# A two-layer encoder trunk on one core: first panel in quarters, norm vectors loaded later, scaling of X moved to DVE, taps moved ahead of a rest, row sums in fp32r

## The chip, the core and the metric

One NeuronCore of a Trainium2 chip runs the whole program. The metric is the device time of one execution in microseconds. The kernel before was run three times; a profile of one further execution gives the trace that is read here.

## What is computed

Two post-norm layers over 256 tokens of 1024 channels, in float32:

```python
# layer 0                                # layer 1
mix = windowed_gqa(x, w_qkv, sink, w_o)  # conformer_conv(x, pw1, dw (31 taps), norm, pw2)
x = layer_norm(ALPHA * x + mix, ln_mix_g, ln_mix_b)
ffn = swiglu(x, w_gate, w_up, w_down)    # moe_swiglu: top 2 of 8 experts, each a SwiGLU
x = layer_norm(ALPHA * x + ffn, ln_ffn_g, ln_ffn_b)

def conformer_conv(x, ...):
    a, g = split(x @ pw1_w + pw1_b)
    h = depthwise_conv31(a * sigmoid(g)) + dw_b
    return silu(layer_norm(h)) @ pw2_w + pw2_b
```

The hidden width of both SwiGLU kinds is 3584. All weights are float32 in HBM, about 440 MB with the eight experts, and each is read once.

## The kernel before, in words

The code is written by hand for five engines, each with its own instruction list, and they meet only at semaphores; nothing is scheduled by a planner. The weights come in **panels** of 128 partitions by 2048 floats (1 MB). SP's queue loads each panel into one of 7 buffers `raw`. ACT rounds it to fp32r (`round_panel`, into `w_hi`, 3 buffers), DVE forms what the rounding left (`rest_panel`: `w_lo = raw - w_hi`), and TensorE (PE) multiplies in three passes, hi by hi, lo by hi and hi by lo (`three_passes`). The activations are split the same way (`round_xT` on ACT, `rest_xT` on DVE, into `xT_hi` and `xT_lo`). Semaphore `hi_ready` counts rounded panels, `lo_ready` panels with a rest, `panel_used` panels that PE is done with; ACT may round panel n when panel n-3 is used, and SP may load panel n when the rest of panel n-7 is made. Each engine works through its list in order.

Panels are numbered through the program: 6 for QKV (`N_QKV`), 4 for the attention's output (`N_WO`), 42 for the dense SwiGLU, 8 for the first pointwise layer of the convolution module (`N_PW1`), 4 for the second (`N_PW2`), and 42 for each expert (`N_MOE`).

**Start.** SP loads the identity, X in two halves, the first two QKV panels, constants and the other QKV panels. POOL's queue loads the attention sinks and, through `load_norm(0, ...)`, two vectors spread over 128 partitions into `ln_gb`, which the first LayerNorm reads. PE transposes X, ACT and DVE split it, then ACT and DVE split panel 0 and PE starts on it. Later DVE makes the rotary terms (`rope_terms`) of each half of a QKV column block and POOL adds them (`rope_added`), two of them ahead of DVE's next pair.

**Convolution layer.** After the LayerNorm of layer 0 PE runs the 8 pointwise panels; ACT makes sigmoids after panels 2 and 6 (counted from `N_PW1`), DVE gates (`gated`), and the 31 taps are done in two ways: DVE does the first two of 8 channel tiles with one multiply-add per tap and tile (`convolve`), PE does the other six as matmuls against matrices that POOL builds (`tap_matrices`, a ring of 4, six in all) from rows of `glu` that SP and ACT copy (`shift`). POOL also scales X by ALPHA and adds the bias `pw2_b` for the residual; `x_scaled` counts that, and the last shifts wait for it, since they overwrite `pw2_b`.

**Routing.** PE makes the router's logits, DVE the top two, 8 one-hot matrices `pick` and the numbers `row_of`. PE sums `pick` times `row_of` (`row_sums(e)`: 4 matmuls of 128x128 by 2 columns), which gives the rows that POOL gathers for each expert. Experts 0 to 3 are summed, then PE waits for the rows of expert 0 and transposes them, then experts 4 to 7. After that a loop over the experts runs to the end.

## Time and profile before

| | us |
|---|---|
| median of 3 runs | 1682.22 (1681.4 to 1683.9) |
| the profiled execution | 1683.21 |
| its span from first to last instruction | 1681.4 |

The trace counts microseconds from the first instruction. The loop over the experts takes from 538 us to 1650 us of the span, the dense layer from 132 us to 370 us. An engine's list is in order, so a row's idle time "before" names what its next instruction waited for. In the rows, L1091 to L1093 are the three passes, L516 is `round_panel`, L721 is `rest_panel`; a duration of a matmul reaches over the start of the next, and the distance of two starts is what one costs.

### The profile page before, as it was taken

What the parts mean: (1) busy time and instruction counts of PE and PEld (TensorE: products, weight loads), DVE (VectorE), ACT (ScalarE), POOL (GpSimd) and SP (SyncE); (2) the same over time, 40 slices, a digit from 0 to 9 for tenths busy, and PEclk for the clock granted to TensorE, in tenths of its full rate; (3) what the DMA queues carried; (4) which work ended last, traced back from release to release, by engine and by line L of the source; (5) the groups of instructions that cost most, each with busy time, mean ns of one, the idle gap of its engine ahead of it and who ended that gap; (6) DMA issues with size and microseconds to landing.
All of it is one profiled execution on the core that took longest, in us unless ns stands there. A gap on an engine that the chain in (4) does not pass through costs nothing.

```text
span 1681.4 us, 20048 instructions
## 1 busy us (share of the span) xinstructions
PE 1576.1 (94%) x7485; PEld 1275.8 (76%) x7486; DVE 1179.2 (70%) x905; ACT 920.8 (55%) x703; POOL 137.5 (8%) x104
## 2 busy tenths in 40 slices
PE   6788999998878999999997999999999999999993
PEld 5567888878657888888886888888887887887882
DVE  3675454557764888444443888888888888888886
ACT  3544433333232776334333777777777777777772
POOL 0103000004402001000000001001001001001000
PEclk9899999998995999999998999999999999999996
DMA  9336555543533999555554999999999999999991
GB/s 294 99 126 193 187 188 193 182 151 133 165 113 104 347 364 344 192 188 176 185 180 160 331 364 353 380 364 348 380 369 347 375 362 357 378 360 360 372 348 76
DMA packets 190528, 440.86 MB, mean 262 GB/s; under 512 B 11796, under 2 KB 15053, under 8 KB 190480
## 3 DMA queue, kind: packets, MB, share of 16 engines
q1 hardware_dynamic: 182272, 428.79, 72.2%
q0 software_dynamic: 6928, 10.24, 1.8%
q10 hardware_dynamic: 1280, 1.16, 0.3%
q8 instruction: 34, 0.56, 0.1%
q14 instruction: 14, 0.11, 0.0%
HBM read 439.76 MB, written 10.49 MB: 268 GB/s over the span
## 4 chain that ended last, share of the span: by engine, by line
PE 88%; DVE 6%; ACT 1%; issue 1%; POOL 1%; DMA 1%; ACTq 0%; SPq 0%; DVEq 0%; POOLq 0%
PE psum L1091 28%; PE psum L1093 27%; PE psum L1092 27%; PE psum L1260 2%; DVE w_lo L721 2%; POOL tap_mats L447 1%; ACT w_hi L516 1%; PE psum L1454 1%; DMA raw<-in_attn_w_qkv_dram 1%; PE psum L1394 1%; PE psum L1332 1%; DVE probs L767 1%; DVE row_max L772 1%; DVE stats L817 1%; DVE X L831 0%
## 5 line engine op out<-in xcount | busy, mean ns | idle before, releaser
L721 DVE TENSOR_TENSOR w_lo<-raw,w_hi 128x2048 fp32r<-128x2048 f32 x402 | 929.6, 2318 | 330.3 <-ACT w_hi L516 326.1
L516 ACT ACTIVATE w_hi<-raw 128x2048 fp32r<-128x2048 f32 x402 | 768.7, 1915 | 369.9 <-PE psum L1093 338.0
L1091 PE MATMUL psum<-w_hi,xg_hi 128*128 128x512 f32 x1008 | 405.7, 402 | 9.1 <-issue 8.7
L1093 PE MATMUL psum<-w_hi,xg_lo 128*128 128x512 f32 x1008 | 400.7, 398 | 0.0
L1092 PE MATMUL psum<-w_lo,xg_hi 128*128 128x512 f32 x1008 | 398.5, 395 | 0.0
L1091 PE MATMUL psum<-w_hi,hT_hi 128*128 128x512 f32 x616 | 244.8, 397 | 4.8 <-DVE hT_lo L859 4.8
L1093 PE MATMUL psum<-w_hi,hT_lo 128*128 128x512 f32 x616 | 244.2, 396 | 0.0
L1092 PE MATMUL psum<-w_lo,hT_hi 128*128 128x512 f32 x616 | 243.9, 396 | 0.0
L1091 PEld LDWEIGHTS psum<-w_hi,xg_hi 128*128 128x128 f32 x1008 | 190.4, 189 | 57.5 <-issue 10.9
L1093 PEld LDWEIGHTS psum<-w_hi,xg_lo 128*128 128x128 f32 x1008 | 190.1, 189 | 46.4
L1092 PEld LDWEIGHTS psum<-w_lo,xg_hi 128*128 128x128 f32 x1008 | 190.6, 189 | 44.3
L1091 PE MATMUL psum<-w_hi,xT_hi 128*128 128x512 f32 x336 | 134.4, 400 | 13.2 <-DVE w_lo L721 8.2
L1091 PEld LDWEIGHTS psum<-w_hi,hT_hi 128*128 128x128 f32 x616 | 116.0, 188 | 33.0 <-issue 2.7
L1093 PEld LDWEIGHTS psum<-w_hi,hT_lo 128*128 128x128 f32 x616 | 116.1, 188 | 28.1
L1092 PEld LDWEIGHTS psum<-w_lo,hT_hi 128*128 128x128 f32 x616 | 116.1, 188 | 28.1
L1092 PE MATMUL psum<-w_lo,xT_hi 128*128 128x512 f32 x336 | 133.1, 396 | 0.0
L1093 PE MATMUL psum<-w_hi,xT_lo 128*128 128x512 f32 x336 | 133.0, 396 | 0.0
L583 ACT ACTIVATE hT_hi<-psum 128x512 fp32r<-128x512 f32 (+1 forms) x63 | 43.8, 695 | 134.6 <-PE psum L1260 134.6
L493 POOL DMA_INDIRECT y_rows<-ye,row_at x16 | 24.7, 1542 | 1039.7 <-DVE ye L909 1037.2
L604 ACT ACTIVATE h_silu<-psum 128x512 f32<-128x512 f32 (+1 forms) x63 | 43.7, 694 | 87.6 <-PE psum L1093 87.6
L859 DVE TENSOR_TENSOR hT_lo<-psum,hT_hi 128x512 fp32r<-128x512 f32 (+1 forms) x63 | 50.6, 803 | 50.9 <-ACT hT_hi L583 50.9
L1091 PEld LDWEIGHTS psum<-w_hi,xT_hi 128*128 128x128 f32 x336 | 64.7, 192 | 27.9 <-issue 8.6
(172 smaller groups left out, 1021.8 us busy)
## 6 DMA issues: line engine op xcount, KB each, us to landing
raw<-in_moe_w_gate_dram SPq DMA_DIRECT2D x114, 1024.0 KB, 6.2
raw<-in_moe_w_up_dram SPq DMA_DIRECT2D x112, 1024.0 KB, 6.1
raw<-in_moe_w_down_dram SPq DMA_DIRECT2D x112, 1024.0 KB, 6.0
raw<-in_ffn_w_gate_dram SPq DMA_DIRECT2D x14, 1024.0 KB, 5.1
raw<-in_ffn_w_up_dram SPq DMA_DIRECT2D x14, 1024.0 KB, 5.0
raw<-in_ffn_w_down_dram SPq DMA_DIRECT2D x14, 1024.0 KB, 4.9
raw<-in_conv_pw_w_dram SPq DMA_DIRECT2D x12, 1024.0 KB, 5.0
raw<-in_attn_w_qkv_dram SPq DMA_DIRECT2D x6, 1024.0 KB, 16.0
```

Of the source, the lines that this page charges most:

```text
L447: nc.gpsimd.tensor_tensor(tap_mats[:, at:at + D].rearrange("p (a c) -> p a c", c=QUAD), quads, own, ALU.mult).then_inc(tap_mat_ready, 1)
L493: pool.indirect_dma_start(y_rows[:, :], bass.IndirectOffsetOnAxis(row_at[:, e, st, 1:2], 0), ye[:, st, :], None, bounds_check=2 * T - 1, o ...
L516: nc.scalar.activation(w_hi[:, n0 % SPLIT, :], raw[:, n0 % RAW, :], ACT.Copy).then_inc(hi_ready, 1)
L583: nc.scalar.activation(hT_hi[:, t0:t0 + nt].rearrange("p t k n -> p t (k n)"), psum[:, 2:2 + nt, :], ACT.Copy).then_inc(hT_hi_ready, 1)
L604: nc.scalar.activation(h_silu[:, 0:nt, :], psum[:, 0:nt, :], ACT.Silu).then_inc(silu_done, 1)
L721: nc.vector.tensor_tensor(w_lo[:, n0 % SPLIT, :], raw[:, n0 % RAW, :], w_hi[:, n0 % SPLIT, :].bitcast(fp32), ALU.subtract).then_inc(lo_rea ...
L767: nc.vector.scalar_tensor_tensor(probs[:, k, 2 * b:2 * b + 2, :].rearrange("p q t -> p (q t)"), bank(2 * (s % 2) + b), HD ** -0.5, mask[:, ...
L859: nc.vector.tensor_tensor(flat(hT_lo), psum[:, 2:2 + nt, :], flat(hT_hi).bitcast(fp32), ALU.subtract).then_inc(hT_lo_ready, 1)
L1091: nc.tensor.matmul(o, st[0], mv[0], start=start, stop=False)
L1092: nc.tensor.matmul(o, st[0], mv[1], start=False, stop=False)
L1093: return nc.tensor.matmul(o, st[1], mv[0], start=False, stop=stop)
L1260: last = nc.tensor.transpose(bank(ub[tt], kk * P, kk * P + P), h[:, tt, kk * P:kk * P + P], ident)
```

## The change

Five edits. (1) Panel 0 is loaded, rounded, split and multiplied in four quarters of 128x512, each with its own semaphores (`quarter_in`, `quarter_hi`, `quarter_lo`); PE takes one quarter for both token tiles, then the next. (2) `load_norm(0, ...)` moves from the head of POOL's list to behind a wait for the first `rope_terms`. (3) ALPHA times X plus `pw2_b` is made by DVE in one instruction for each token tile, between the rests of pointwise panels 1 and 2; POOL's four first tap matrices wait for `lo_ready` of pointwise panel 1. (4) DVE does 11 taps rather than 6 ahead of the rest of pointwise panel 7. (5) `pick` and `row_of` are declared fp32r, so that the 32 row-sum matmuls are fp32r matmuls.

```diff
@@ -145,7 +145,7 @@
         router_scope = ExitStack()
-        pick = sb("pick", [P, EXPERTS, TT, T], where=router_scope)
+        pick = sb("pick", [P, EXPERTS, TT, T], f32r, where=router_scope)
         router_scope.close()
@@ -166,7 +166,7 @@
         slot = sb("slot", [P, TT, EXPERTS])
-        row_of = sb("row_of", [P, TT, EXPERTS, 2])
+        row_of = sb("row_of", [P, TT, EXPERTS, 2], f32r)
         row_at = sb("row_at", [P, EXPERTS, TT, 2], u32)
@@ -178,6 +178,8 @@
         landed = [sem(f"landed{i}") for i in range(RAW)]
+        quarter_in = [sem(f"quarter_in{k}") for k in range(4)]
+        quarter_hi, quarter_lo = sem("quarter_hi"), sem("quarter_lo")
         hi_ready = sem("hi_ready")
@@ -234,7 +236,7 @@
         for n in range(N_MOE):
-            seen[n % RAW] += 2 if N_WO <= n < N_WO + 4 else 1
+            seen[n % RAW] += 2 if N_WO <= n < N_WO + 4 else 1 if n else 0
             dmas_before[n] = seen[n % RAW]
@@ -298,6 +300,9 @@
+        def quarter(t, k):
+            return t[:, 0, 512 * k:512 * k + 512]
         def shift(queue, half, j):
@@ -333,7 +338,11 @@
                     n = N_QKV + 2 * c + half
-                    load(n, None, [(raw_as(n, 4), wide(attn_w_qkv[0], half, c))])
+                    if n:
+                        load(n, None, [(raw_as(n, 4), wide(attn_w_qkv[0], half, c))])
+                        continue
+                    for k in range(4):
+                        sp.dma_start(quarter(raw, k), attn_w_qkv[0][P * k:P * k + P, 0:512]).then_inc(quarter_in[k], 16)
                 if c == 0:
@@ -353,7 +362,7 @@
                 if half == 2:
-                    sp.wait_ge(x_scaled, 3)
+                    sp.wait_ge(x_scaled, 2)
                 for j in range(SHIFTS if half == 0 else 2):
@@ -385,10 +394,11 @@
+            nc.gpsimd.memset(minus_half[:, :], -0.5).then_inc(half_set, 1)
+            pool.wait_ge(rope_terms, 1)
             load_norm(0, ln_mix_g[0], ln_mix_b[0])
-            nc.gpsimd.memset(minus_half[:, :], -0.5).then_inc(half_set, 1)
             for c in range(3):
@@ -448,15 +458,9 @@
             pool.wait_ge(taps_ready, 2)
+            pool.wait_ge(lo_ready, N_PW1 + 2)
             for t in range(TAP_RING):
                 tap_matrices(t)
-            pool.wait_ge(xT_psum, 12)
-            nc.gpsimd.tensor_scalar(X[:, :, :], X[:, :, :], ALPHA, None, ALU.mult).then_inc(x_scaled, 1)
-            pool.wait_ge(x_scaled, 1)
-            pool.wait_ge(conv_in, 208)
-            for tt in range(TT):
-                nc.gpsimd.tensor_tensor(X[:, tt, :], X[:, tt, :], pw2_b, ALU.add).then_inc(x_scaled, 1)
@@ -524,7 +528,11 @@
             round_xT(0)
-            for n in range(6):
+            for k in range(4):
+                act.wait_ge(quarter_in[k], 16)
+                nc.scalar.activation(quarter(w_hi, k), quarter(raw, k), ACT.Copy).then_inc(
+                    hi_ready if k == 3 else quarter_hi, 1)
+            for n in range(1, 6):
                 round_panel(n)
@@ -657,7 +665,7 @@
                 if half == 2:
-                    act.wait_ge(x_scaled, 3)
+                    act.wait_ge(x_scaled, 2)
                 for j in (2, 3):
@@ -730,7 +738,14 @@
             rest_xT(0)
-            for n in range(6):
+            for k in range(4):
+                if k < 3:
+                    dve.wait_ge(quarter_hi, k + 1)
+                else:
+                    dve.wait_ge(hi_ready, 1)
+                nc.vector.tensor_tensor(quarter(w_lo, k), quarter(raw, k), quarter(w_hi, k).bitcast(fp32),
+                                        ALU.subtract).then_inc(lo_ready if k == 3 else quarter_lo, 1)
+            for n in range(1, 6):
                 rest_panel(n)
@@ -936,6 +951,11 @@
             rest_panel(N_PW1 + 1)
+            dve.wait_ge(xT_psum, 12)
+            dve.wait_ge(conv_in, 208)
+            for tt in range(TT):
+                nc.vector.scalar_tensor_tensor(X[:, tt, :], X[:, tt, :], ALPHA, pw2_b, ALU.mult,
+                                               ALU.add).then_inc(x_scaled, 1)
             dve.wait_ge(taps_ready, 2)
@@ -971,9 +991,9 @@
             dve.wait_ge(glu_done, 4)
-            convolve(0, 6)
+            convolve(0, 11)
             rest_panel(N_PW1 + 7)
-            convolve(6, 13)
+            convolve(11, 13)
             gated(1)
@@ -1004,7 +1024,7 @@
             rest_panel(N_MOE)
-            dve.wait_ge(x_scaled, 3)
+            dve.wait_ge(x_scaled, 2)
             layer_norm(2, lambda tt, k: bank(2 * tt + k), 1.0, summed(2, N_PW2 + 4))
@@ -1173,8 +1193,20 @@
             transpose_x(0)
+            for k in range(4):
+                if k == 0:
+                    wait_xT(0, 0)
+                if k < 3:
+                    pe.wait_ge(quarter_lo, k + 1)
+                else:
+                    pe.wait_ge(lo_ready, 1)
+                for tt in range(TT):
+                    last = three_passes(bank(tt), x_cols(k, tt), panel(0, 512 * k, 512 * k + 512), k == 0, False)
+            last.then_inc(panel_used, 1)
             for c in range(3):
                 for half in range(2):
+                    if c == 0 and half == 0:
+                        continue
                     wait_xT(0, half)
```

How the lists stand then, at the places that matter. The first is ACT at the start of the program, before and then changed: the rounding of X and of the first panels (`quarter_in0` to `quarter_in3` are the landings of the quarters, `landed1` that of panel 1).

```order
L521 ACTIVATE xT_hi<-psum 128x512 [waits xT_psum] x4
L516 ACTIVATE w_hi<-raw 128x2048 [waits landed0]
L516 ACTIVATE w_hi<-raw 128x2048 [waits landed1]
L516 ACTIVATE w_hi<-raw 128x2048 [waits landed2]
L516 ACTIVATE w_hi<-raw 128x2048 [waits panel_used,landed3]
```

```order
L525 ACTIVATE xT_hi<-psum 128x512 [waits xT_psum] x4
L533 ACTIVATE w_hi<-raw 128x512 [waits quarter_in0]
L533 ACTIVATE w_hi<-raw 128x512 [waits quarter_in1]
L533 ACTIVATE w_hi<-raw 128x512 [waits quarter_in2]
L533 ACTIVATE w_hi<-raw 128x512 [waits quarter_in3]
L520 ACTIVATE w_hi<-raw 128x2048 [waits landed1]
L520 ACTIVATE w_hi<-raw 128x2048 [waits landed2]
```

One rounding of 2048 columns has become four of 512, each behind its own landing; DVE's rests of panel 0 and PE's matmuls are cut in the same way.

The second is DVE in the convolution layer from the split of X on, before and then changed (`shifted` is the tensor in whose tail `pw2_b` lies).

```order
L728 TENSOR_TENSOR xT_lo<-psum,xT_hi 128x512 [waits xT_hi_ready] x4
L721 TENSOR_TENSOR w_lo<-raw,w_hi 128x2048 [waits hi_ready]
L721 TENSOR_TENSOR w_lo<-raw,w_hi 128x2048 [waits hi_ready,pads_zero,taps_ready]
L721 TENSOR_TENSOR w_lo<-raw,w_hi 128x2048 [waits hi_ready] x2
L948 SCALAR_TENSOR_TENSOR glu<-psum,conv_cols,cv 128x256 [waits sig_done,panel_used]
L948 SCALAR_TENSOR_TENSOR glu<-psum,conv_cols,cv 128x256 [waits sig_done] x3
L721 TENSOR_TENSOR w_lo<-raw,w_hi 128x2048 [waits hi_ready] x2
L959 TENSOR_SCALAR cv<-glu,taps,conv_cols 128x256 [waits glu_done]
L959 TENSOR_SCALAR cv<-glu,taps,conv_cols 128x256
L963 SCALAR_TENSOR_TENSOR cv<-glu,taps,cv 128x256 [waits conv_dve] x10
L721 TENSOR_TENSOR w_lo<-raw,w_hi 128x2048 [waits hi_ready]
```

```order
L736 TENSOR_TENSOR xT_lo<-psum,xT_hi 128x512 [waits xT_hi_ready] x4
L729 TENSOR_TENSOR w_lo<-raw,w_hi 128x2048 [waits hi_ready]
L957 SCALAR_TENSOR_TENSOR X<-X,shifted 128x1024 [waits conv_in,xT_psum]
L957 SCALAR_TENSOR_TENSOR X<-X,shifted 128x1024
L729 TENSOR_TENSOR w_lo<-raw,w_hi 128x2048 [waits hi_ready,pads_zero,taps_ready]
L729 TENSOR_TENSOR w_lo<-raw,w_hi 128x2048 [waits hi_ready] x2
L968 SCALAR_TENSOR_TENSOR glu<-psum,conv_cols,cv 128x256 [waits sig_done,panel_used]
L968 SCALAR_TENSOR_TENSOR glu<-psum,conv_cols,cv 128x256 [waits sig_done] x3
L729 TENSOR_TENSOR w_lo<-raw,w_hi 128x2048 [waits hi_ready] x2
L979 TENSOR_SCALAR cv<-glu,taps,conv_cols 128x256 [waits glu_done]
L979 TENSOR_SCALAR cv<-glu,taps,conv_cols 128x256
L983 SCALAR_TENSOR_TENSOR cv<-glu,taps,cv 128x256 [waits conv_dve] x20
```

Two multiply-adds on 128x1024 stand new between the rests of pointwise panels 1 and 2, and ten of the fourteen taps behind the rest of panel 7 now stand ahead of it.

The third is POOL at the same place, before and then changed.

```order
L386 DMA ln_gb<-in_ln_mix_b_dram 128x1024
L447 TENSOR_TENSOR tap_mats<-consts,taps 128x1024 [waits taps_ready]
L447 TENSOR_TENSOR tap_mats<-consts,taps 128x1024 x3
L455 TENSOR_SCALAR X<-X 128x2048 [waits xT_psum]
L459 TENSOR_TENSOR X<-X,shifted 128x1024 [waits conv_in,x_scaled]
L459 TENSOR_TENSOR X<-X,shifted 128x1024
L447 TENSOR_TENSOR tap_mats<-consts,taps 128x1024 [waits conv_psum] x2
```

```order
L395 DMA ln_gb<-in_ln_mix_b_dram 128x1024
L457 TENSOR_TENSOR tap_mats<-consts,taps 128x1024 [waits lo_ready,taps_ready]
L457 TENSOR_TENSOR tap_mats<-consts,taps 128x1024 x3
L457 TENSOR_TENSOR tap_mats<-consts,taps 128x1024 [waits conv_psum] x2
L469 TENSOR_TENSOR cv_rstd<-cv_var,minus_half 128x2 [waits cvar_ready]
```

The scaling and the two additions are gone, and the first tap matrix waits for `lo_ready` as well.

## Rows read from the trace of the kernel before

**Rows 1.** Stretches: attention, experts 2 to 7 (busy per engine, PEclk, DMA share, GB/s).

```profile
60.00:100.00 40.00, 27.42 (x176) 18.84 (x176) 35.38 (x103) 30.69 (x88) 0.00 (x0) 0.85 0.00 1
1000.00:1600.00 600.00, 599.53 (x2655) 481.71 (x2654) 518.41 (x291) 436.38 (x291) 37.78 (x25) 1.00 1.00 364
```

**Rows 2.** Chain that ended last, at the start: start, length, what.

```profile
2.15 12.25 DMA raw<-in_attn_w_qkv_dram
...
16.37 2.30 DVE w_lo L721
...
18.81 0.77 PE psum L1091
...
26.70 0.23 PE psum L1093
```

**Rows 3.** Chain in the convolution layer.

```profile
383.08 11.12 DVE w_lo L721
...
394.34 0.55 PE psum L1091
394.89 0.21 PE psum L1092
...
408.40 0.36 PE psum L1091
...
431.79 0.35 PE psum L1091
...
441.48 16.22 POOL tap_mats L447
```

**Rows 4.** Routing, timelines of TensorE and POOL: start, length, instructions [idle before].

```profile
521.66 6.96 PE L1454 MATMUL psum<-row_of,pick 128*128 128x2 f32 x32 [1.42 <-DVE pick L924]
...
530.22 6.83 PE L1454 MATMUL psum<-row_of,pick 128*128 128x2 f32 x32
...
524.65 1.11 POOL L485 DMA_INDIRECT x_slots<-x_rows,row_at  x1 [12.10 <-DVE row_at L930]
```

**Rows 5.** First gather's DMA issue (us to landing); chain at the loop's start.

```profile
x_slots<-x_rows,row_at POOLq DMA_INDIRECT x1, 3.1
...
538.32 0.79 PE psum L1091
```

**Rows 6.** Start, timelines of POOL, ACT and DVE; stretch 9 to 19 us.

```profile
2.57 0.56 POOL L386 DMA_DIRECT2D ln_gb<-in_ln_mix_b_dram  x1
...
10.64 0.60 ACT L521 ACTIVATE xT_hi<-psum 128x512 fp32r<-128x512 f32 x1 [0.26 <-PE psum L1152]
11.27 0.69 DVE L728 TENSOR_TENSOR xT_lo<-psum,xT_hi 128x512 fp32r<-128x512 f32 x1 [0.16 <-ACT xT_hi L521]
...
9.00:19.00 10.00, 1.79 (x9) 1.42 (x8) 3.88 (x4) 4.95 (x4) 0.00 (x0) 1.00 1.04 386
```

**Rows 7.** DMA issues of the first 20 us: KB, us to landing.

```profile
ln_gb<-in_ln_mix_b_dram POOLq DMA_DIRECT2D x1, 512.0 KB, 10.5
```

**Rows 8.** DVE where it waits for the last QKV panel.

```profile
54.16 0.42 DVE L745 TENSOR_TENSOR rope_cos<-psum,consts 128x256 f32<-128x256 f32 x1 [6.66 <-PE psum L1093]
```

**Rows 9.** TensorE's last matmul of pointwise panel 0.

```profile
389.31 0.28 PE L1093 MATMUL psum<-xT_hi,w_lo 128*128 128x256 f32 x1
```

**Rows 10.** DVE in the convolution layer.

```profile
405.97 4.49 DVE L721 TENSOR_TENSOR w_lo<-raw,w_hi 128x2048 fp32r<-128x2048 f32 x2 [7.41 <-ACT w_hi L516]
...
421.06 4.04 DVE L963 SCALAR_TENSOR_TENSOR cv<-glu,taps,cv 128x256 f32<-128x256 f32 x10
429.36 2.29 DVE L721 TENSOR_TENSOR w_lo<-raw,w_hi 128x2048 fp32r<-128x2048 f32 x1 [4.26 <-ACT w_hi L516]
...
437.82 1.66 DVE L948 SCALAR_TENSOR_TENSOR glu<-psum,conv_cols,cv 128x256 f32<-128x256 f32 x4 [0.63 <-PE psum L1093]
439.39 14.33 DVE L963 SCALAR_TENSOR_TENSOR cv<-glu,taps,cv 128x256 f32<-128x256 f32 x36
```

**Rows 11.** POOL in the convolution layer.

```profile
380.87 7.52 POOL L447 TENSOR_TENSOR tap_mats<-consts,taps 128x1024 f32<-128x1024 f32 x4
```

## The prediction, made before the changed kernel ran

> **What bounds the kernel now.** I read the stretches first. In the loop over the experts TensorE is busy 599.5 of 600 us [rows 1], so what another engine gains there counts for nothing; what can be won lies where TensorE stands idle ahead of the loop. Then the chain that ended last, which shows three such places that the change touches.
>
> At the start the chain is a transfer, a rounding and a rest: panel 0 lands at 14.40 (2.15 + 12.25), its rest is made from 16.37 for 2.30 us, and TensorE begins at 18.81, 0.14 us behind it [rows 2]. From there it works through the QKV panels, so a start earlier by so much carries through.
>
> In the convolution layer one rest stands on the chain with 11.12 us, where such a rest takes 2.3 [rows 2, 3]. POOL runs beside it: four tap matrices from 380.87 for 7.52 us [rows 11], and then the scaling of X. TensorE ended pointwise panel 0 at 389.4 [rows 9] and begins panel 1 at 394.34. Of the later panels, 48 matmuls each, four lie between 408.40 and 431.79: 5.85 us a panel, 0.12 a matmul. Panel 1 is slower: if panel 2 took 5.85 too it began at 408.40 - 5.85 = 402.55, so panel 1 took 8.2 us, its first matmuls 0.21 each [rows 3]. Later stand 16.22 us in which TensorE waits for the fifth tap matrix; POOL has it in hand from 441.48 [rows 3], while DVE goes through 36 taps without a break from 439.39 to 453.7 [rows 10].
>
> In the routing TensorE's row sums take 6.96 and 6.83 us [rows 4], and the loop's first matmul is at 538.32 [rows 5].
>
> **Norm vectors and quarters (edits 1 and 2).** The two vectors fill 0.5 MB each. The second was issued at 2.57 [rows 6] and landed 10.5 us later [rows 7], at 13.1, so both came ahead of panel 0's landing. At 386 GB/s [rows 6] their 1.05 MB are 2.7 us: without them the panel is complete at about 11.7, and panel 1, another 2.7 us of transfer, at 14.4. The quarters, 0.68 us of transfer each, land from about 9.7 on. ACT is busy with X until 10.64 + 0.60 = 11.24 and DVE until 11.27 + 0.69 = 11.96 [rows 6]; a quarter (128x512) should cost them what those pieces of X cost, 0.60 and 0.69. With X as before, the first quarter is rounded at 11.85, its rest made at 12.65, and TensorE begins at 12.8. X shares the DMA with the vectors too; if it comes 1 us earlier, 11.8. I take 12.2, a gain of **6.6 us**. The other end: if the panel lands no earlier, the first quarter lands at 14.4 - 3 x 0.68 = 12.4, and TensorE begins at 13.8, a gain of 5.0; the far end is 7.2. The next quarters keep up: panel 0 takes TensorE 8.1 us (18.81 to 26.93 [rows 2]), 2.0 a quarter against DVE's 0.69. It ends at 20.3; panel 1 is ready at 14.4 + 1.9 + 2.3 = 18.6, or at 2.7 more, 21.3, at that other end, where panel 0 ends at 21.9.
>
> The vectors go behind the first rotary terms, and POOL's additions come 1.1 us later (two issues of 0.56 [rows 6]). DVE waits for two of them, but afterwards stands idle 6.66 us for the last QKV panel [rows 8], which hides it; past that cover each us would count in full. Their megabyte now shares the DMA with panels of the attention's output and the dense layer. These are wanted after the attention, and from 60 to 100 us the DMA moves nothing [rows 1], so it costs nothing.
>
> **Scaling of X (edit 3).** Without POOL beside it the rest of pointwise panel 1 takes 2.3 us from 383.08, done at 385.4. TensorE, done with panel 0 at 389.4, goes on at once and ends panel 1 at 389.4 + 5.85 = 395.25 instead of 402.55: **7.3 us**. What follows (sigmoids, roundings, rests) hangs on that panel and moves as a whole. New on DVE are two multiply-adds of 128x1024. One of 128x256 costs 0.40 us [rows 10], so 1.6 each at most; by a rest's 2.3 us for 2048 columns, 1.15. I take 1.2: 385.4 to 387.8, then the rest of panel 2 to 390.1, wanted at 395.25. Then DVE waits for a rounding that hangs on the sigmoids, until 405.97 - 7.3 = 398.7; before, this pause was 7.41 us [rows 10]. POOL's four tap matrices fit in it, 390.1 to 397.6, and are wanted only at 430.5. The margin to the next rest, for which TensorE waited before at 408.40 [rows 3], is 1.1 us.
>
> **Taps (edit 4).** Ten more taps at 0.40 us are 4.0 us, and DVE stood idle 4.26 ahead of that rest, waiting for ACT [rows 10]. They fit with 0.26 to spare; if they run over, each us delays TensorE's last panel, which waits for just this rest (431.79 [rows 3]). What they leave is 4 us of idle time ahead of the gates at 437.82, where DVE already waited 0.63 us for TensorE [rows 10]. The 36 taps behind and the fifth tap matrix stay as they are. So **0**.
>
> **Row sums (edit 5).** The first half's 16 matmuls show as 32 instructions [rows 4] of 0.217 us: two pieces for each float32 matmul. An fp32r matmul is one piece, and at the slow distance one with 256 columns costs 0.21 [rows 3]. I take 0.21 for one of 2 columns too. Expert 0's four sums then end 0.85 us earlier, the gather goes out at 523.8 instead of 524.65 [rows 4] and lands 3.1 us later [rows 5], at 526.9. TensorE has done four experts by 525.0 and now waits for it; its transposes, 1.8 us with their wait, end at 528.8, and the other 16 sums at 532.2 instead of 537.05 (530.22 + 6.83 [rows 4]): **4.8 us**. The 1.27 us from there to the loop [rows 5] stay. The bounds: nothing, if 2 columns cost as before, and at half a piece (0.107) 7.1: the gather comes 1.3 us earlier, and the last 16 sums take 1.7.
>
> The Trainium skill ("FP8 and Floating Point Precision", TensorE Precision Notes) says that true float32 goes through the array in four passes. By that an fp32r matmul would cost a quarter of the 0.435 us, near the lower of these two prices. The rows show two pieces, and I follow them.
>
> **The sum.** 6.6 + 7.3 + 0 + 4.8 = 18.7 us. The profiled execution took 1683.21, of which its span is 1681.4; the median of the runs is 1682.22, 1 us below it. From the median: **1663.5 us**, 1.1% less.
>
> **The rivals.**
> (a) POOL gets ahead of the scaling. At 385.4 the rest's end frees both DVE's multiply-adds and POOL's matrices. Should POOL start first, its four hold DVE until 392.9, as they held the rest before [rows 3, 11], and the rest of panel 2 ends at 397.6 instead of 390.1: TensorE waits 2.5 us, and loses up to 2.35 more to slow matmuls, as in panel 1 before (8.2 less 5.85). Then the edit gives 2.5 us, and the time is 1668.3. Against it: DVE's next instruction stands ready in its list, while POOL has to see a semaphore, and POOL's instruction of 441.48 got no turn among DVE's 36 taps. For it: four POOL instructions in a row likewise kept DVE out. Chance 0.15.
> The Trainium skill ("SBUF — State Buffer", SBUF: two separate sides) calls the port pair of DVE and GpSimd an exclusive lock, held for a whole instruction by whichever starts first. By that alone POOL might slip in between two DVE instructions; the 16.22 us at 441.48 speak against it.
> (b) fp32r with 2 columns is no faster: 1668.3. For it: the trace has no fp32r matmul so narrow. Chance 0.1.
> (c) It costs half a piece, the bound of 7.1 us: 1661.2, chance 0.12.
> (d) The first panel gains 5.0 only: 1665.1, chance 0.12.
> (e) Slower than before. ACT's list differs in the experts' loop too: register instructions stand one place later, behind a rounding. If each of the 336 expert panels took 0.056 us longer, the 18.7 us would be gone; at 0.07 it is 1687. Against it: ACT is busy 436 of 600 us there [rows 1], idle 0.8 us a panel. Chance 0.03.
>
> **How the numbers follow.** The forecast has 0.44 with its own errors (1661 to 1666), (a) to (e) have 0.52, and 0.04 is left for what I don't see. The range, 1658 to 1670, leaves out (e), (a) and (b) together at 1673, and surprises. A measurement tells 0.2%, 3.4 us, from no change, so up to 1678.8 counts as faster. Only a surprise, or several of these together, ends between that and 1685.6: same 0.04. Slower 0.04, faster 0.92.
>
> **What would show it.** TensorE's first panel matmul at 12.2 (11.6 to 13.8), its quarters without a gap; no rest of 11 us in the convolution layer and no pause ahead of pointwise panel 1; POOL's matrices in DVE's pause; the last rest still right behind its rounding; 32 pieces of row sums instead of 64, and TensorE idle some 1.8 us ahead of the transposes. I am wrong if TensorE waits for panel 1 of QKV or for pointwise panel 2 or 3, or if row sums still stand 0.43 us apart.

## The result, and the profile after

| | median | lowest to highest |
|---|---|---|
| before | 1683.06 us | 1681.4 to 1684.56 (4 runs) |
| after | 1671.99 us | 1671.32 to 1672.65 (4 runs) |

The ratio is 0.9932, with a 95% interval of 0.992 to 0.9943: 11.1 us less. Forecast were 18.7 us less, 1663.5, with a range of 1658 to 1670; the result lies outside. The profiled execution of after has a span of 1669.5 us, against 1681.4.

To see where the time went I cut both spans at four events that every trace shows: TensorE's first panel matmul, its first matmul of pointwise panel 0, its first router matmul, and the loop's first matmul.

| stage, us | before | after | gain | forecast |
|---|---|---|---|---|
| start to first panel matmul | 18.81 | 13.41 | 5.4 | 6.6 |
| to pointwise panel 0 | 363.13 | 365.32 | -2.2 | 0 |
| to the router (convolution) | 126.81 | 119.44 | 7.4 | 7.3 |
| to the experts' loop (routing) | 29.57 | 25.75 | 3.8 | 4.8 |
| to the end (loop) | 1143.1 | 1145.6 | -2.5 | 0 |

**Start.** The chain of waits of after, where [rows 2] had the panel's landing:

```profile
1.64 7.66 DMA X<-in_x_dram
9.35 1.98 PE psum L1172 x8
11.35 0.60 ACT xT_hi L525
11.98 0.69 DVE xT_lo L736
12.67 0.61 DVE w_lo L746
13.41 0.76 PE psum L1111
```

The quarters wait for nothing. The second half of X ends the first wait, at 9.30; TensorE's transposes of it stood at 8.63 before and stand at 9.35 now, so it came later, not earlier. The vectors' move costs nothing, as forecast: DVE still waits 5.26 us for the last QKV panel ([rows 8] had 6.66), and from 60 to 100 us the DMA has room for them ([rows 1]: 1 GB/s). DVE's timeline and the stretch:

```profile
47.97 0.42 DVE L760 TENSOR_TENSOR rope_cos<-psum,consts 128x256 f32<-128x256 f32 x1 [5.26 <-PE psum L1113]
```

```profile
60.00:100.00 40.00, 27.52 (x177) 18.15 (x178) 36.72 (x99) 27.87 (x86) 0.00 (x0) 0.87 0.08 22
```

**Convolution.** DVE's timeline of after (start, length, [idle before]), which answers to [rows 3, 10], and POOL's, which answers to [rows 11]:

```profile
379.79 2.28 DVE L729 TENSOR_TENSOR w_lo<-raw,w_hi 128x2048 fp32r<-128x2048 f32 x1
381.99 4.07 DVE L957 SCALAR_TENSOR_TENSOR X<-X,shifted 128x1024 f32<-128x1024 f32 x2
385.98 4.00 DVE L729 TENSOR_TENSOR w_lo<-raw,w_hi 128x2048 fp32r<-128x2048 f32 x1
395.39 4.49 DVE L729 TENSOR_TENSOR w_lo<-raw,w_hi 128x2048 fp32r<-128x2048 f32 x2 [5.42 <-ACT w_hi L520]
...
410.49 8.00 DVE L983 SCALAR_TENSOR_TENSOR cv<-glu,taps,cv 128x256 f32<-128x256 f32 x20
418.78 2.29 DVE L729 TENSOR_TENSOR w_lo<-raw,w_hi 128x2048 fp32r<-128x2048 f32 x1 [0.29 <-ACT w_hi L520]
...
427.24 1.66 DVE L968 SCALAR_TENSOR_TENSOR glu<-psum,conv_cols,cv 128x256 f32<-128x256 f32 x4 [4.58 <-PE psum L1113]
```

```profile
382.22 11.41 POOL L457 TENSOR_TENSOR tap_mats<-consts,taps 128x1024 f32<-128x1024 f32 x4 [4.56 <-DVE w_lo L729]
```

The rest of panel 1 takes 2.28 us instead of 11.12. POOL did not wait for DVE's pause: from 382.22 its matrices alternate with the multiply-adds (2.0 us each) and stretch the rest of panel 2 to 4.00. That rest still ends at 389.98, ahead of TensorE's need. The last rest waits 0.29 us for its rounding as forecast (0.26), and the gates wait 4.58 us for TensorE.

**Routing and loop.** TensorE's and POOL's timelines of after, for [rows 4, 5]:

```profile
511.09 3.63 PE L1486 MATMUL psum<-row_of,pick 128*128 128x2 f32 x16 [1.42 <-DVE pick L939]
517.67 1.97 PE L1364 MATMUL psum<-consts,x_slots 128*128 128x128 f32 x8 [2.95 <-DMA x_slots<-x_rows,row_at]
519.30 3.55 PE L1486 MATMUL psum<-row_of,pick 128*128 128x2 f32 x16
523.92 0.79 PE L1111 MATMUL psum<-w_hi,xg_hi 128*128 128x512 f32 x1 [1.07 <-issue]
```

```profile
513.60 1.97 POOL L489 DMA_INDIRECT x_slots<-x_rows,row_at  x1 [11.65 <-issue]
```

There are 32 pieces instead of 64, 0.22 us each, as forecast. But the gather's issue takes 1.97 us instead of 1.11, and ahead of it stands "issue" (nothing that the profile shows) where [rows 4] had the row index.

Inside the loop two rows tell where most of the 2.5 us went. In the page's list of DMA queues the row of q8, the queue that carries instructions, reads for before and for after (packets, MB, share):

```profile
q8 instruction: 34, 0.56, 0.1%
```

```profile
q8 instruction: 39, 0.64, 0.2%
```

And at the change from the third to the fourth expert TensorE pauses, where before it went on without a gap. Its timeline of after:

```profile
1027.39 0.40 PE L1113 MATMUL psum<-w_hi,hT_lo 128*128 128x512 f32 x1
1029.51 0.49 PE L1111 MATMUL psum<-w_hi,xg_hi 128*128 128x512 f32 x1 [1.72 <-DVE w_lo L729]
```

The profile's page puts this down to DVE. Yet DVE had made two panels' rests by 1026.47, of which the first was wanted here. Before, the last packet of q8 came at 916.5; of the later ones of after, three fall at 1016.0, 1025.6 and 1031.4. Put against before matmul by matmul, the loop of after loses 1.9 us at this pause and most of the rest at the change from two tiles to one, where TensorE always pauses (7.39 us before, 8.42 here).

### The profile page after: what moved, and what is told of

Read it like the earlier page. It is cut to its first block, busy times and chain, and to the rows that moved or that the text cites. A ratio compares the mean times of both kernels' runs of the same rounds, so it can differ in the third digit from the quotient of the medians.

```text
span 1669.5 us, 19993 instructions
## 1 busy us (share of the span) xinstructions
PE 1567.6 (94%) x7453; PEld 1267.4 (76%) x7454; DVE 1174.1 (70%) x910; ACT 921.1 (55%) x706; POOL 128.6 (8%) x101
## 4 chain that ended last, share of the span: by engine, by line
PE 89%; DVE 6%; issue 1%; ACT 1%; POOL 1%; DMA 1%; ACTq 0%; SPq 0%; DVEq 0%; POOLq 0%
PE psum L1111 28%; PE psum L1113 28%; PE psum L1112 28%; PE psum L1292 2%; POOL tap_mats L457 1%; DVE w_lo L729 1%; ACT w_hi L520 1%; PE psum L1426 1%; PE psum L1364 1%; DVE probs L782 1%; DVE row_max L787 1%; DVE stats L832 1%; DMA X<-in_x_dram 0%; DVE X L846 0%; PE psum L1463 0%
## 5 line engine op out<-in xcount | busy, mean ns | idle before, releaser
L729 DVE TENSOR_TENSOR w_lo<-raw,w_hi 128x2048 fp32r<-128x2048 f32 x401 | 918.1, 2295 | 321.2 <-ACT w_hi L520 315.8
```

The lines of the kernel that those rows point to most:

```text
L729: nc.vector.tensor_tensor(w_lo[:, n0 % SPLIT, :], raw[:, n0 % RAW, :], w_hi[:, n0 % SPLIT, :].bitcast(fp32), ALU.subtract).then_inc(lo_rea ...
```

## The experiments

All stages by the same cuts, with the packets of q8 and the length of the first gather's issue. Times in us; the first column of times is a median of runs, the others are one profiled execution's.

```
run              median   first   to pw    to rtr  to loop  to end   q8  gather
before          1682-84   18.81  363.13   126.81   29.57   1143.1   34   1.11
after           1671.99   13.41  365.32   119.44   25.75   1145.6   39   1.97
e1_start        1677.66   13.39  363.07   127.15   29.55   1143.1   34   1.11
e2_conv         1676.26   18.85  362.82   119.59   30.17   1143.9   34   1.97
e3_sums         1683.41   18.84  362.84   126.64   25.02   1148.4   39   1.11
e4_taps_back    1671.70   13.43  363.48   119.95   26.01   1147.0   39   1.97
e5_sums_pad     1682.82   18.83  363.08   132.73   24.50   1143.0   34   1.11
e6_after_pads   1653.96   13.39  363.19   126.06   24.50   1127.0   34   1.11
e7_x_behind     1678.02   10.43  370.87   120.07   26.25   1147.1   39   1.97
e8_norms_late   1680.63   16.55  363.31   127.17   29.20   1143.7   34   1.11
e9_shift        1668.05   18.81  363.56   130.00   29.33   1125.7   34   1.11
e10_pads        1665.51   13.32  363.16   120.06   24.73   1143.4   34   1.11
e11_pads_shift  1649.02   13.29  362.13   119.78   25.65   1126.4   34   1.11
e12_start       1648.39   10.34  362.83   119.66   24.90   1128.9   34   1.11
e13_after_again 1671.30   13.38  362.78   120.05   25.68   1145.0   39   1.97
e14_aligned     1637.13   10.13  361.80   120.05   25.01   1120.4   34   1.11
e15_gap96       1659.51   18.81  362.10   127.11   29.16   1119.6   34   1.11
```

**The edits one by one.** e1_start is the kernel before with edits 1 and 2, e2_conv with 3 and 4, e3_sums with 5; e4_taps_back is the kernel after without edit 4:

```diff
-            convolve(0, 11)
+            convolve(0, 6)
             rest_panel(N_PW1 + 7)
-            convolve(11, 13)
+            convolve(6, 13)
```

> The kernel before with edits 1 and 2 alone (first panel in quarters, norm vectors later). Theory A: the first panel matmul comes 5.4 us earlier (at 13.4 instead of 18.8, as in the kernel after, bound by the landing of X), but by the first layer norm after the dense layer only about 3.2 us of it are left, because the stretches of slow matmuls after TensorE's pauses (attention, start and end of the dense layer) come out longer; so 3 us in all, 1680. Rival B: those 2.2 us were lost by something else in the kernel after, and the whole 5.4 us arrive at the end: 1677.5. Rival C: the loss of 2.3 us in the experts' loop of the kernel after comes from these edits too: 1 us in all, 1682.

Measured: ratio 0.9965 (0.9951 to 0.9978). The 5.4 us of the start arrive at the end nearly whole (5.1 us of span): Theory A, that longer slow stretches eat them, is wrong, and B is right.

> The kernel before with edits 3 and 4 alone (scaling of X on DVE, more taps ahead of the last rest). Theory A: the rest of pointwise panel 1 takes 2.3 us instead of 11.1, the pointwise panels come 7.4 us earlier, and this reaches the end: 1675.6. Rival C: the experts' loop loses 2.3 us whenever the code ahead of it has changed: 5.1 us in all, 1678.

Ratio 0.9958 (0.9944 to 0.9971). The convolution gains 7.2 us. C is wrong, the loop loses 0.9 us at most; but the routing loses 0.6, with the gather at 1.97 us although no row sum has changed.

> The kernel before with edit 5 alone (row sums in fp32r). Theory A: the sums take 32 instructions instead of 64, 0.21 us each; the gather goes out 2.0 us behind the first half's last row index because POOL's code for it is loaded just then, and the loop begins 3.6 us earlier: 1679.4 if this reaches the end. Rival D: the later gather in the kernel after was an accident of what else shifted, and here the loop begins 4.8 us earlier: 1678.2. Rival C: of either, 2.3 us are lost at changes of the expert inside the loop: 1681.7.

Ratio 1.0 (0.9991 to 1.0009): edit 5 alone is worth nothing. The routing is 4.55 us shorter, with the gather at 1.11 us (Theory D), and the loop 5.3 us longer. The loss in the loop belongs to this edit, and its size was under-rated. Matmul by matmul, 2.9 of the 5.3 us are the pause at the change to the fourth expert (2.74 us idle). Behind it the granted clock was 0.57 for 4 us, where after had 1.00: eight matmuls came 0.43 us apart instead of 0.23, 1.6 us more. e4_taps_back and e7_x_behind show the same after pauses of 2.10 and 2.61 us (0.68 and 0.61).

> The kernel after with edit 4 undone: six taps ahead of the last rest, seven behind it. Theory A: edit 4 is worth nothing, since the gates behind it wait for TensorE 4.6 us in the kernel after and 0.6 before: the same as the kernel after, 1672, to 0.5 us. Rival: the taps count, 4 us slower than the kernel after, 1676.

1671.7 (1668.41 to 1673.88), and 119.95 us of convolution against 119.44: edit 4 is worth nothing that can be measured, as forecast.

**Where the loop loses.** Edit 5 changes TensorE's program by 64 instructions, ahead of the loop. In e5_sums_pad as many are put back in another place:

```diff
                 if t == 4:
                     pe.wait_ge(glu_done, 8)
                     mean(PE_TILES[0:3], True, False)
+                    for _ in range(16):
+                        nc.tensor.matmul(bank(3, 0, 2), ident, ident[:, 0:2], start=True, stop=True)
```

> The kernel before with edit 5 and, to make up for the 32 matmuls and 32 weight loads that edit 5 takes out of TensorE's program ahead of the experts' loop, 16 float32 matmuls with 2 columns (also 64 instructions) put where TensorE waits 16 us for the fifth tap matrix; nothing reads their result. Theory E (code position): TensorE's program is loaded in pieces of 16 KB; edit 5 moved the loop by 64 instructions against these pieces, and the loop now needs a piece more, loaded at the change to the third and fourth expert. Then with the loop back in its place the loads fall from 39 to 34, the loop loses nothing, and the 4.5 us of the routing reach the end: 1679. Rival F (the row sums in fp32r themselves, or the earlier start of the loop, cause the loss): 39 loads, 4.2 us lost at the fourth expert, 1683.5.

Theory E holds: q8 is back at 34 packets, the loop takes 1143.0 us, as before, and the routing gains 5.1. The median did not follow (ratio 1.0003), since I had misread a row: the 16.22 us of [rows 3] are the length of POOL's instruction, and TensorE works through most of them. In the kernel before TensorE's timeline shows the wait itself, 0.86 us, and without pads (e3_sums) 1.67; the two rows:

```profile
457.75 7.11 PE L1394 MATMUL psum<-shifted,tap_mats 128*32 128x256 f32 x128 [0.86 <-POOL tap_mats L447]
457.35 7.11 PE L1397 MATMUL psum<-shifted,tap_mats 128*32 128x256 f32 x128 [1.67 <-POOL tap_mats L450]
```

With them (e5_sums_pad) the pads stand in the way, and the taps behind them run slower at first:

```profile
457.03 3.63 PE L1394 MATMUL psum<-consts 128*128 128x2 f32 x32
460.59 8.80 PE L1399 MATMUL psum<-shifted,tap_mats 128*32 128x256 f32 x128
```

> The kernel after with the same 64 instructions on TensorE, and three small memsets on POOL where edit 3 took three instructions from it. Theory E: 34 loads, nothing lost in the loop, 2.3 us earlier than the kernel after there; and the gather's instruction is no longer loaded in the moment that it is wanted: it goes out 0.9 us earlier, and the loop begins so much earlier: 1672.0 - 3.2 = 1668.8. Rival F: 39 loads, 1672. Rival G (only the gather's delay is an accident): 1669.7.

The pads in the kernel after, with three memsets on POOL:

```diff
+        pool_pad = sb("pool_pad", [P, 3])
         minus_half = sb("minus_half", [P, TT])
...
             for t in range(TAP_RING):
                 tap_matrices(t)
+            pool.wait_ge(xT_psum, 12)
+            nc.gpsimd.memset(pool_pad[:, 0:1], 0.0)
+            pool.wait_ge(conv_in, 208)
+            for i in (1, 2):
+                nc.gpsimd.memset(pool_pad[:, i:i + 1], 0.0)
```

Ratio 0.9821 (0.9808 to 0.9833), 15 us better than any theory. Two parts are as Theory E has them: 34 packets, and a gather whose issue follows the row index and takes 1.11 us, as POOL's timeline shows:

```profile
517.70 1.11 POOL L496 DMA_INDIRECT x_slots<-x_rows,row_at  x1 [11.08 <-DVE row_at L952]
```

In the five profiles with the late gather (after, e2, e4, e7, e13) a packet of q14, the other instruction queue of the profile's page, with 8,192 bytes, falls within 0.2 us of the gather's start; in all others the last one ahead of the gather came over 13 us earlier. That the late gathers waited for their own instructions is argued from this, not shown.

The rest was not expected: the loop took 1127.0 us. The new tile had moved all tiles behind it by 32 bytes; e9_shift takes that up. e10_pads repeats the test cleanly, with the pads in two places where TensorE waits over 3.5 us, and a tile of 11 columns, 64 bytes with its rounding up:

```diff
+                    if j == 0:
+                        for _ in range(8):
+                            nc.tensor.matmul(bank(4, 0, 2), ident, ident[:, 0:2], start=True, stop=True)
                     pe.wait_ge(probs_ready, j + 1)
...
+            for _ in range(8):
+                nc.tensor.matmul(bank(4, 0, 2), ident, ident[:, 0:2], start=True, stop=True)
             transpose_x(1)
...
+        pool_pad = sb("pool_pad", [P, 11])
```

> The kernel after with POOL's three memsets and with 64 instructions on TensorE, now 8 float32 matmuls each in two places where TensorE waits over 3.5 us (for the first probabilities, and for the layer norm behind the attention); the memsets' tile has 64 bytes, so the tiles behind it stay as they were against 64. Theory E: the gather goes out 1.1 us behind its row index instead of 1.5 and takes 1.1 us instead of 2.0, the loop needs 34 loads and loses nothing: 1672.0 - 0.9 - 2.3 = 1668.8. Rival M2 (any gap speeds up the matmuls): 1652.

Ratio 0.989 (0.9874 to 0.9905), and at the change to the fourth expert TensorE's timeline has no pause:

```profile
1024.90 0.40 PE L1120 MATMUL psum<-w_hi,hT_lo 128*128 128x512 f32 x1
1025.13 0.39 PE L1118 MATMUL psum<-w_hi,xg_hi 128*128 128x512 f32 x1
```

With the two programs back in place the five edits are worth 17.9 us by the medians, 0.8 less than forecast; the stages of the profiled execution give 16.7 (5.5 at the start, 6.7 in the convolution, 4.8 in the routing, the loop 0.3 longer). The 17.9 are 3.3 us more than Theory E gave; the stage to the pointwise panels, 363.16 us against 365.32, has 2.2 of them.

**The 2.2 us on the way.**

> The kernel after, unchanged, profiled once more. Theory S (the 2.2 us that the first profile of it lost between the first panel matmul and pointwise panel 0 are scatter: after equal pauses TensorE's clock comes back at once in one execution and 3 us late in another): this stretch takes 363.1 to 363.7 us, as in the kernel before and the runs with the same start, instead of 365.3, and the median stays within 1 us of 1672. Rival T (the kernel after loses them in every execution): 365.3 again. In either case the pause at the change to the fourth expert and the late gather come again.

1671.3 (1668.7 to 1672.57), and this time the stage takes 362.78 us, even less than Theory S gave: scatter. The place is the end of the dense layer, where TensorE pauses 2.37 us. In the first profile of after the granted clock is then 0.59 for 4 us (stretch, busy per engine, PEclk, DMA share, GB/s); in the second it is full. First profile, then second:

```profile
358.30:362.30 4.00, 3.97 (x11) 3.16 (x12) 3.45 (x2) 2.32 (x2) 0.00 (x0) 0.59 0.06 5
```

```profile
357.00:361.00 4.00, 3.84 (x16) 3.02 (x17) 3.43 (x3) 2.45 (x2) 0.00 (x0) 1.00 0.00 0
```

The pause in the loop and the gather at 1.97 us came again. This second profile is of the lowest of its four times; what the others spend 3 us more on was not looked at.

**The start.** Edit 2 alone, and the kernel after with X's second half behind the quarters:

> The kernel before with edit 2 alone (norm vectors behind the first rotary terms), panel 0 whole. Theory J (the transfer of the norm vectors delays panel 0 by its share, 2.7 us at 386 GB/s): the panel lands at 11.7 instead of 14.4 and TensorE begins at 16.1 instead of 18.8; 1681. Rival K (the transfers at the start are not bound by the sum of bytes): the panel lands within 1 us of 14.4, and all of edits 1 and 2 comes from the quarters.

Ratio 0.9987 (0.9978 to 0.9996). The chain has the panel's landing at 12.15 (14.40 before):

```profile
2.15 10.00 DMA raw<-in_attn_w_qkv_dram
```

So the vectors cost 2.25 us (2.7 forecast) of the 5.4, and the quarters bring the other 3.1. X's second half is late already here, with panel 0 whole: TensorE takes it up at 9.48, against 8.63 before. So that delay came with the vectors' move; why is not shown.

```diff
                     for k in range(4):
                         sp.dma_start(quarter(raw, k), attn_w_qkv[0][P * k:P * k + P, 0:512]).then_inc(quarter_in[k], 16)
+                    load_x(1)
...
-            round_xT(0)
+            round_xT(0, (0, 1))
             for k in range(4):
...
+            round_xT(0, (2, 3))
```

> The kernel after with the second half of X, which panel 0 does not need, moved behind the four quarters: in SP's issues, in TensorE's transposes, in ACT's roundings and DVE's rests. Theory H (the start of the kernel after is bound by X's second half, which lands at 9.3, and by what ACT, DVE and TensorE do with it ahead of the first quarter): the first panel matmul comes at 9 to 11 instead of 13.4, a gain of 2.4 to 4.4 us at the QKV panels, perhaps half a us less at the end: 1668.5. Rival I (the quarters themselves land no earlier than 11): no gain, 1672; or the second half of X is late for panel 1, and TensorE waits at 18.

Theory H is right for the start (10.43), and the whole is slower, 1678.02. TensorE transposed X's second half only behind panel 0, and ACT's rounding of panel 1 stood behind that piece. TensorE's timeline:

```profile
17.38 1.03 PE L1177 MATMUL psum<-consts,X 128*128 128x128 f32 x8
...
23.37 0.50 PE L1116 MATMUL psum<-w_hi,xT_hi 128*128 128x512 f32 x1 [4.95 <-DVE w_lo L733]
```

e11_pads_shift is e10_pads with the tile of 32 bytes; e12_start adds this order of X, with the transposes behind the first quarter:

```diff
                     last = three_passes(bank(tt), x_cols(k, tt), panel(0, 512 * k, 512 * k + 512), k == 0, False)
+                if k == 0:
+                    transpose_x(0, (2, 3))
```

> The same, but with a tile that moves the others by 32 bytes, as in the run before that had pads in the convolution. Theory M and E together: that run's 1654.0 less the 5.8 us that its pads cost in the convolution, 1648. If the two don't add up: above 1652.

1649.02, ratio 0.9791 (0.9777 to 0.9804): the parts add up.

> The same, and X's second half behind the quarters, its transposes on TensorE behind the first quarter instead of behind the fourth. Theory H: the first panel matmul at 10.4; X's second half (landed at 10.4) is transposed from 13 on, and panel 1, whose rest ends at 18.9 as in the kernel after, begins about 1.6 us earlier than there: 1646.5. Rival N: TensorE waits for panel 1 or 2 all the same and nothing is gained, 1648.

TensorE begins at 10.34 and waits 0.74 us for panel 1 at 19.85:

```profile
10.34 0.77 PE L1123 MATMUL psum<-w_hi,xT_hi 128*128 128x512 f32 x1 [2.10 <-DVE w_lo L757]
...
19.85 0.47 PE L1123 MATMUL psum<-w_hi,xT_hi 128*128 128x512 f32 x1 [0.74 <-DVE w_lo L740]
```

The loop begins 3.1 us earlier than in e11_pads_shift, but takes 2.5 us longer, and the median, 1648.39, is only 0.6 us less. TensorE's pause at the change from two tiles to one is 9.36 us here and 8.59 there (7 to 9 in all runs). Behind it the granted clock was 0.50 and then 0.75 in two stretches of 4 us, against 0.63 and 1.00 there; the pause and this clock make 2.2 of the 2.5 us.

**The place of the stationary operand.**

```diff
+        gap = sb("gap", [P, 8])
         router = sb("router", [P, KT, EXPERTS])
```

> The kernel before with nothing changed but a gap of 32 bytes a partition in SBUF ahead of the tile router, so that router and every tile behind it (h, hT_hi, hT_lo, xg_hi, xg_lo, x_slots) begin 32 bytes later: at a multiple of 64 bytes, where they stood 32 past one. Theory M (the 0.229 us between matmuls of 512 columns in the run with the pads, where it is 0.233 in the kernel after, come from where the stationary operand lies): the experts' loop takes 1.3% less, the panels of the dense layer that read hT too, its others not: 14.5 + 1.9 us less than before, 1666.5. Rival L (they come from something else in that run, the pads or the chip): 1683.

The kernel before with this line alone: 1668.05, ratio 0.9905 (0.989 to 0.992). Its loop is 17.4 us shorter, its convolution 3.2 longer. In the kernel before itself the difference is to be seen, in TensorE's timeline of the dense layer: eight steps with xT take 1.82 us, 0.228 each, ten with hT 2.34, 0.234 each, at full clock:

```profile
176.83 0.39 PE L1091 MATMUL psum<-w_hi,xT_hi 128*128 128x512 f32 x1
...
178.65 0.40 PE L1093 MATMUL psum<-w_hi,xT_lo 128*128 128x512 f32 x1
178.88 0.39 PE L1091 MATMUL psum<-w_hi,hT_hi 128*128 128x512 f32 x1
...
181.22 0.40 PE L1092 MATMUL psum<-w_lo,hT_hi 128*128 128x512 f32 x1
```

> The run with X's second half behind the quarters, but the gap of 32 bytes placed behind the tiles of the attention and the convolution, so that only the tiles of the experts (h, hT, xg and those behind) move, and the convolution's (glu, cv) stand at a multiple of 64 bytes again as before. Theory M (the 3 us that the run with nothing but the gap lost in the convolution come from its tiles' new place): the stretch from pointwise panel 0 to the router takes 119.5 us, the whole 1645. Rival: 3 us lost again, 1648.4.

```diff
+        pool_pad = sb("pool_pad", [P, 11])
...
+        gap = sb("gap", [P, 8])
         h_silu = sb("h_silu", [P, TT, BANK])
```

1637.13, ratio 0.9719 (0.9706 to 0.9733), but for another reason than expected: the convolution takes 120.05 us, as with the gap elsewhere, so there was nothing to win back, and the loop is 8.4 us shorter than in e12_start. With both tiles the experts' tiles begin at a multiple of 128 bytes. (The places are worked out from the sizes of the tiles declared ahead, each rounded up to 32 bytes; no trace shows an address.) So I read the median step between matmuls of each kind in all traces: 227 ns with xT, whose tiles begin at such a multiple, in all of them; with hT and xg 232 where they begin 32 bytes past one (before, after), 229 at 64 (e6, e9, e11, e12), 234 at 96 (e10), 227 at 0. The medians mislead at 32 and 96: the mean step with xg, pauses and slow clock left out, is 234 ns at both, 230 at 64 and 229 at 0, and the loops at 32 and 96 take the same time (1143.1 and 1143.4).

```diff
+        gap = sb("gap", [P, 24])
         h_silu = sb("h_silu", [P, TT, BANK])
```

> The kernel before with nothing changed but a gap of 96 bytes ahead of h_silu, so that the experts' tiles (h, hT, xg) begin at a multiple of 128 bytes as xT does; the tiles of the attention and the convolution stay where they were. Theory M as the last run mends it (the matmul of 512 columns follows the place of its stationary operand against 128 bytes: 227 ns at a multiple, as xT shows in every run, 229 at 64 past one, 232 at 32, 234 at 96): 4096 matmuls and more of the experts and the dense layer's down panels take 5 to 6 ns less, the loop 27 us and the dense layer 2: 1655. Rival (only 64 bytes matter, and the run before owed its further gain to something else): as with the gap of 32 bytes, 1668. The 3 us that the gap of 32 bytes lost in the convolution do not come, if they belong to the convolution's tiles; they come again if any gap costs them.

1659.51, ratio 0.9855 (0.9838 to 0.9871): the kernel before, with 96 bytes left free, is faster than the kernel after. The size came out at 23.5 us in the loop instead of 27. In 500 us of the loop (stretch, busy and instructions of TensorE first) before, e9_shift and e15_gap96 have 2212, 2246 and 2261 matmuls:

```profile
1100.00:1600.00 500.00, 499.62 (x2212) 401.48 (x2211) 432.17 (x243) 363.16 (x242) 30.22 (x20) 1.00 1.00 364
```

```profile
1100.00:1600.00 500.00, 499.21 (x2246) 408.35 (x2245) 437.88 (x246) 369.71 (x246) 29.56 (x20) 1.00 1.00 369
```

```profile
1100.00:1600.00 500.00, 498.98 (x2261) 410.77 (x2260) 440.16 (x247) 372.33 (x247) 29.26 (x20) 1.00 1.01 373
```

The convolution, 127.11 us, lost nothing. Of e9_shift's 3.2 us, 2.0 lie at the fifth tap matrix, most of them in a granted clock of 0.57 in the 4 us behind TensorE's wait for it, where the kernel before has 1.00. The tiles' places alone don't cost it, as e11 and e12 have the same and took 119.8 and 119.7; the rest stays open.

## Why the prediction was wrong

By the stages of the two profiled executions the edits gained 11.9 us where 18.7 were forecast. The 6.8 between are 1.2 at the start, 1.0 in the routing, 2.5 in the loop and 2.2 on the way to the convolution.

- **Edits 1 and 2, 6.6 forecast, 5.4 measured.** The mechanism was right, the term mis-sized. It rested on X landing "as before" or 1 us earlier; X's second half landed 0.7 us later (by edit 2, as e8 shows), and the first quarter stood behind it in the lists of TensorE, ACT and DVE, though panel 0 needs only the first half. Moved behind, TensorE begins at 10.4 (e7, e12). Later panels kept up, and the vectors' new place cost nothing, as forecast.
- **Edit 3, 7.3 forecast, 7.4.** Right in size. One step of it missed: POOL did not wait for DVE's pause but alternated with it, the half of rival (a) that costs nothing, as the rest of panel 2 still came early.
- **Edit 4, 0.** Right (e4). The sentence that TensorE waits 16.22 us for the fifth matrix was wrong: it waits 0.86 us before and 1.10 after, as 16.22 is the length of POOL's instruction.
- **Edit 5, 4.8 forecast, 3.8 in the routing, of which the loop takes back 2.5.** The price of a piece was about right, 0.22 us against 0.21, and the routing alone gains 4.6 to 5.1 (e3, e5) where the gather goes out on time. The gather was late in the kernel after because of edit 3: three instructions fewer on POOL (e2 has it without edit 5, and three memsets cure it in e6 and e10). TensorE then waited 2.95 us for the rows, not 1.8.
- **The step that failed** is the loop, for which the sum 6.6 + 7.3 + 0 + 4.8 has no term: with TensorE busy 599.5 of 600 us there, the prediction counted only what could be won ahead of it. The start of the loop moved about as reckoned (1.07 us behind the sums, against 1.27); the loop itself became 2.5 us longer, and 5.3 in e3. Edit 5 took 64 instructions out of TensorE's program, and the loop behind them then needed five packets of 16 KB more and paused at the change to the fourth expert. All five profiles with 39 packets (after, e3, e4, e7, e13) have that pause, of 1.6 to 2.7 us, and lose 1.9 to 5.3 us in the loop; none with 34 has it. Among those whose expert tiles stand at the same place against 128 bytes (e1, e2, e5, e8) the loop comes within 0.9 us of before. Putting 64 instructions back (e5 against e3) removes the packets, the pause and the loss. Rival (e) looked for a cost in the loop on ACT only.
The Trainium skill ("Runtime: NRT & Kernel Launch", Instruction fetch mechanics) says that an engine's instructions are refilled in blocks of 16 KiB, 256 instructions, and that a taken branch to a block that isn't there waits for its fetch. The packets of 16,384 bytes on q8 and the pause at the loop's end agree with that, and so does its cure by shifting the program; the packets on q14 have 8,192 bytes instead. Which block was missed was not traced: that the 64 instructions cause the pause is shown, that a missing block is the way is argued.
- **The rest** of the gap, some 2 us, lay in the first profile ahead of the convolution, where the clock came back 3 us late after a pause; e13 has it not, so no term of the sum answers for it. The median of the kernel after didn't move with it, so what its usual execution loses besides the loop and the gather is only shown in part. e10's 17.9 us (16.7 by its stages) say that the edits themselves were sized about rightly, but for the start.

## What to carry to other kernels

An edit that changes how many instructions stand ahead of a loop can change how the loop's program is loaded: compare the packets of the instruction queues before and after, and the pauses at the loop's ends, before blaming the data path; here 64 instructions cost up to 5.3 us. Count a pause from the row of the engine that pauses, not from the length of what it is waiting for. And when TensorE is busy all the time, look at the step between its matmuls: if two kinds of the same shape differ at full clock, look where their operands lie.

## What the runs showed of the hardware that I had not expected

- A matmul of 512 columns with a 128x128 stationary operand came every 227, 229, 232 or 234 ns (medians) as that operand's tile began 0, 64, 32 or 96 bytes past a multiple of 128. By the mean the last two are alike, 234. Over the experts' loop 0 against 32 bytes is 23.5 us of 1143. No edit of the change touches this; with the pads and X's new order it makes the fastest version, 1637.13.
- 64 instructions fewer on TensorE made the loop behind them up to 5.3 us longer, and three fewer on POOL a DMA's issue 0.86 us longer (1.97 against 1.11).
- After equal pauses of 2.37 us the granted clock was 0.59 or 1.00 in the next 4 us, in two executions of one kernel.
